# A decoder block whose rotary queries and keys are made as channels by tokens instead of being transposed

### What does this kernel compute?

```python
def rotary(t, positions):                      # t: (B, S, heads, 128)
    half = t.shape[-1] // 2
    inv_freq = ROPE_BASE ** (-jnp.arange(half, dtype=jnp.float32) / half)
    ang = positions.astype(jnp.float32)[:, :, None] * inv_freq
    cos = jnp.cos(ang)[:, :, None, :]
    sin = jnp.sin(ang)[:, :, None, :]
    t1 = t[..., :half].astype(jnp.float32)
    t2 = t[..., half:].astype(jnp.float32)
    out = jnp.concatenate([t1 * cos - t2 * sin, t1 * sin + t2 * cos], axis=-1)
    return out.astype(t.dtype)

def hybrid_mixer(h, positions, w_in, ...):
    proj = h @ w_in
    q, k, v, g_ret, c_val, c_gate, gate_r, gate_c = jnp.split(proj, _in_splits(), axis=-1)
    q = rotary(q.reshape(B, S, RET_HEADS, RET_DK), positions)
    k = rotary(k.reshape(B, S, RET_HEADS, RET_DK), positions) * (RET_DK ** -0.5)
    ret = retention_chunkwise(q, k, v)         # scores = q k^T * decay, causal
    ret = jax.nn.silu(g_ret) * head_group_norm(ret, ret_gn_gain)
    u = c_val * jax.nn.sigmoid(c_gate)
    u = causal depthwise convolution of u, 31 taps, + b_dw
    conv = jax.nn.silu(layer_norm(u, conv_ln_gain, conv_ln_bias)) @ w_pw2
    merged = jax.nn.sigmoid(gate_r) * ret + jax.nn.sigmoid(gate_c) * conv
    return merged @ w_out
```

### What was edited?

The chunks q and k are multiplied with the weights stationary, so that each of their four banks holds the 128 channels of one head by 512 tokens. They are emptied straight into qT and kT. The angles, sines and cosines are made as 128 channels by 512 tokens, each frequency on two partitions, from positions that a DMA writes to all partitions, and the sign of the sine's second half is turned. The rotation multiplies each half of the partitions by the sine into the other half of the partitions of a temporary, multiplies the whole by the cosine and adds. The eight transposing jobs and their copies are gone, qT and kT move to another region, and so does ret_scores. The DMA of the positions is issued after the transposes of x.

```diff
--- before.py
+++ after.py
@@ -53,7 +53,7 @@
     causal = np.where((i >= j)[:, None, :], full, 0.0)
     inv_freq = ROPE_BASE ** (-np.arange(P // 2) / (P // 2))
     cols = [causal.reshape(P, -1), full.reshape(P, -1), np.eye(P),
-            np.tile(inv_freq, (P, 1)), np.tile(np.arange(P), (P, 1))]
+            np.tile(np.tile(inv_freq, 2)[:, None], (1, P // 2)), np.tile(np.arange(P), (P, 1))]
     return np.concatenate(cols, axis=1).astype(np.float32)
 
 
@@ -149,14 +149,13 @@
         W = 145 * KB
         hT_hi, hT_lo = at("hT_hi", [P, KD, T], R[0], F32R), at("hT_lo", [P, KD, T], R[1], F32R)
         sub_raw = at("sub_raw", [P, 2, P], R[1])
-        ret_scores = at("ret_scores", [P, 2, NB, T], R[2])
+        ret_scores = at("ret_scores", [P, 2, NB, T], R[1])
         cv_v, cv_s, cv_y, cv_t = (at(f"cv_{n}", [P, T], R[6] + (8 + 2 * i) * KB) for i, n in enumerate("vsyt"))
         squares = at("squares", [P, KD, T], R[6])
         y_hi, y_lo = at("y_hi", [P, KD, T], R[6], F32R), at("y_lo", [P, KD, T], R[7], F32R)
         x1_tmp, x1_junk = at("x1_tmp", [P, NB, D], R[6]), at("x1_junk", [P, NB, D], R[7])
-        qT, kT = at("qT", [P, RET_HEADS, T], R[1]), at("kT", [P, RET_HEADS, T], R[1] + 8 * KB)
         ada_acc2 = at("ada_acc2", [P, 4 * D], R[2])
-        qk = at("qk", [P, NB, QKV], R[2])
+        qT, kT = at("qT", [P, RET_HEADS, T], R[2]), at("kT", [P, RET_HEADS, T], R[2] + 8 * KB)
         x1 = at("x1", [P, NB, D], R[2])
         ada_w = at("ada_w", [P, ADA_BUFS, 2 * D], R[3])
         ada_q = at("ada_q", [P, 2 * ADA_BUFS, D], R[3])
@@ -167,9 +166,10 @@
         gate_tmp = at("gate_tmp", [P, NB, NC], R[5])
         conv_gate = at("conv_gate", [P, NB, D], R[5])
         glu = at("glu", [P, KD, PAD + T], R[6])
-        ang, cos_, rest, sin_ = (at(n, [P, NB, P // 2], R[5] + (8 + i) * KB)
+        pos_i = at("pos_i", [P, T], R[5] + 14 * KB, I32)
+        ang, cos_, rest, sin_ = (at(n, [P, T], R[5] + (8 + 2 * i) * KB)
                                  for i, n in enumerate(("ang", "cos_", "rest", "sin_")))
-        rot_tmp = at("rot_tmp", [P, 2, QKV // 2], R[5])
+        rot_tmp = at("rot_tmp", [P, RET_HEADS, T], R[5])
         retn = val
         conv = at("conv", [P, KD, T], R[7])
         ada_acc1 = at("ada_acc1", [P, 2 * D], R[7])
...
@@ -257,7 +255,7 @@
         causal = tab[:, 0:HP].rearrange("p (h i) -> p h i", h=RET_HEADS)
         decay = tab[:, HP:2 * HP].rearrange("p (h i) -> p h i", h=RET_HEADS)
         ident = tab[:, 2 * HP:2 * HP + P]
-        inv_freq = tab[:, 2 * HP + P:NT - P]
+        inv_freq = tab[:, 2 * HP + P:2 * HP + P + 1]
         iota = tab[:, NT - P:NT]
 
         acts_dram = nc.dram_tensor("acts_dram", [TILES, P, TD], F32, kind="Internal").ap()
@@ -315,7 +313,7 @@
         JOB_BANK = {job: n % 4 for n, job in enumerate(jobs)}
         jobs += [("ada", i) for i in range(2 * NB)]
         JOB_BANK |= {("ada", i): i % 2 for i in range(2 * NB)}
-        later = [("mean", 0), ("var", 0)] + [("rot", i) for i in range(2 * NB)]
+        later = [("mean", 0), ("var", 0)]
         for pair in range(RET_HEADS // 2):
             heads = (2 * pair, 2 * pair + 1)
             if pair:
@@ -401,8 +399,8 @@
             ada_first(KD - 1)
             for u in range(1, SLOTS):
                 weight_unit(u)
-            sp.dma_start(pos_i, positions[0].rearrange("(b p) -> p b", p=P),
-                         allow_slow_non_contiguous=True).then_inc(pos_in, 16)
+            job_is_ready(sp, "xT", 2 * NB - 1)
+            sp.dma_start(pos_i, positions[0].partition_broadcast(P)).then_inc(pos_in, 16)
             done = 0
             for u in range(SLOTS, UNITS):
                 while done < min(ADA_QUARTERS, 6 * (u - SLOTS + 1)):
@@ -662,14 +660,14 @@
                         dst = glu[:, 4 * n + i, PAD:PAD + T]
                         act.wait_ge(glu_zero, 1)
                     elif kind in ("q", "k"):
-                        dst = qk[:, i, NC * (kind == "k"):NC * (kind == "k") + NC]
+                        dst = (qT if kind == "q" else kT)[:, i]
                     elif kind == "v":
                         dst = val[:, i, cols_n]
                     elif kind == "g":
                         dst, func = ret_gate[:, i, cols_n], ACT.Silu
                     elif kind == "gate_r":
                         dst, func = gate_tmp[:, i], ACT.Sigmoid
-                        act.wait_ge(rotated, NB)
+                        act.wait_ge(rotated, 2)
                         if n:
                             act.wait_ge(gate_used, i + 1)
                     else:
@@ -716,12 +714,6 @@
                     for t in range(KD):
                         act.wait_ge(centered, t + 1)
                         act.activation(squares[:, t], conv[:, t], ACT.Square).then_inc(squared, 1)
-            for n in range(2 * NB):
-                b, half = divmod(n, 2)
-                job_is_ready(act, "rot", n)
-                act.activation((kT if half else qT)[:, :, b * P:(b + 1) * P],
-                               job_bank("rot", n).rearrange("p (a b) -> p a b", a=RET_HEADS),
-                               ACT.Copy).then_inc(job_freed("rot", n), 1)
             U = 2 * CH["pw", 0]
             weight_high(U + 2)
             ret_copy(0)
@@ -888,7 +880,7 @@
 
                 ch, half = divmod(u, 2)
                 kind, n = chunks[ch]
-                tokens_stationary = kind not in ("c_gate", "c_val", "query")
+                tokens_stationary = kind not in ("c_gate", "c_val", "q", "k", "query")
                 token_hi, token_lo = (y_hi, y_lo) if kind == "pw" else (hT_hi, hT_lo)
                 pe.wait_ge(w_low, u + 1)
                 for i in range(4):
@@ -970,14 +962,7 @@
             mm.then_inc(job_ready, 1)
             unit(2 * CH["gate_c", 0] + 1)
             chunk("gate_c", 1)
-            for n in range(2 * NB):
-                b, half = divmod(n, 2)
-                pe.wait_ge(rotated, b + 1)
-                transposes(("rot", n), [qk[:, b, (RET_HEADS * half + h) * P:(RET_HEADS * half + h + 1) * P]
-                                        for h in range(RET_HEADS)])
-
-            for n in range(2 * NB):
-                job_is_read(pe, "rot", n)
+            pe.wait_ge(rotated, 2)
 
             def head_products(h):
                 for j in range(NB):
@@ -1183,10 +1168,8 @@
                                          op0=ALU.mult, op1=ALU.add).then_inc(ada_used, 1)
 
             dve.wait_ge(pos_in, 16)
-            st.do(dve.tensor_copy(pos_f, pos_i))
-            for b in range(NB):
-                st.inc(dve.tensor_scalar(ang[:, b], inv_freq, pos_f[:, b:b + 1], None, ALU.mult))
-            st.wait()
+            st.do(dve.tensor_copy(rest, pos_i))
+            st.do(dve.tensor_scalar(ang, rest, inv_freq, None, ALU.mult))
             st.do(dve.tensor_scalar(rest, ang, float(1 / (2 * np.pi)), ROUND_MAGIC, ALU.mult, ALU.add))
             st.do(dve.tensor_scalar(rest, rest, ROUND_MAGIC, None, ALU.subtract))
             for part in (TURN_1, TURN_2, TURN_3):
@@ -1194,7 +1177,8 @@
             dve.tensor_scalar(ang, ang, SIN_LIMIT, -SIN_LIMIT, ALU.min, ALU.max).then_inc(angles, 1)
             dve.wait_ge(angles, 1)
             st.do(dve.scalar_tensor_tensor(out=rest, in0=ang, scalar=-1.0, in1=ang, op0=ALU.mult, op1=ALU.max))
-            dve.tensor_scalar(rest, rest, -1.0, float(np.pi / 2), ALU.mult, ALU.add).then_inc(angles, 1)
+            st.do(dve.tensor_scalar(rest, rest, -1.0, float(np.pi / 2), ALU.mult, ALU.add))
+            dve.tensor_scalar(ang[P // 2:P], ang[P // 2:P], -1.0, None, ALU.mult).then_inc(angles, 1)
 
             def glu_product(n):
                 for i in range(4):
@@ -1225,23 +1209,18 @@
             conv_pass(1)
 
             dve.wait_ge(sines, 2)
-            for i in range(4):
-                bank_is_read(dve, CH["k", 0], i)
-            for b in range(NB):
-                heads = qk[:, b].rearrange("p (h s d) -> p h s d", s=2, d=P // 2)
-                first, second = heads[:, :, 0], heads[:, :, 1]
-                cos_b, sin_b = (v[:, b].unsqueeze(1).broadcast_to([P, 2 * RET_HEADS, P // 2]) for v in (cos_, sin_))
-                t0, t1 = (rot_tmp[:, i].rearrange("p (h d) -> p h d", d=P // 2) for i in range(2))
-                st.inc(dve.tensor_tensor(t0, second, sin_b, ALU.mult))
-                st.inc(dve.tensor_tensor(t1, first, sin_b, ALU.mult))
+            low, high = slice(0, P // 2), slice(P // 2, P)
+            all_heads = [P // 2, RET_HEADS, T]
+            for n, (kind, rows) in enumerate((("q", qT), ("k", kT))):
+                for i in range(4):
+                    bank_is_read(dve, CH[kind, 0], i)
+                for dst, src in ((low, high), (high, low)):
+                    st.inc(dve.tensor_tensor(rot_tmp[dst], rows[src],
+                                             sin_[src].unsqueeze(1).broadcast_to(all_heads), ALU.mult))
                 st.wait()
-                st.inc(dve.tensor_tensor(first, first, cos_b, ALU.mult))
```

(11 more changed lines are left out.)

### What does the profiler show before the change?

The page is one execution under the profiler, slowest core; times in us unless marked ns, Lnnn a source line. Parts: engine busy times, 40 slices in busy tenths (PEclk is TensorE's granted clock), DMA queues, the critical chain, the costliest instruction groups (busy, mean ns, idle before and its releaser), DMA issues.

```text
span 1831.4 us, 27647 instructions
## 1 busy us (share of the span) xinstructions
PE 1726.6 (94%) x8723; PEld 1524.7 (83%) x8723; DVE 1437.7 (79%) x2485; ACT 641.6 (35%) x882; POOL 911.8 (50%) x555
## 2 busy tenths in 40 slices
PE   2999999989869999999999999998999999999994
PEld 2787888768758899999999999998788888888883
DVE  5889999537553958999689999950788888888888
ACT  3333233342232243333434444433333333333332
POOL 1443445532333257777766666665344444444441
PEclk9999999989979999999999999999999999999997
DMA  8762322212212267878879999998999999999993
GB/s 339 270 238 82 114 92 92 69 52 79 112 46 85 89 195 254 288 242 263 284 247 326 340 336 346 339 345 272 318 353 352 352 352 361 355 344 358 356 354 133
DMA packets 314624, 449.93 MB, mean 246 GB/s; under 512 B 16296, under 2 KB 229544, under 8 KB 313549
## 3 DMA queue, kind: packets, MB, share of 16 engines
q1 hardware_dynamic: 276560, 311.48, 49.6%
q0 software_dynamic: 36864, 134.23, 21.1%
q10 hardware_dynamic: 1150, 3.61, 0.5%
HBM read 396.83 MB, written 52.43 MB: 245 GB/s over the span
## 4 chain that ended last, share of the span: by engine, by line
PE 47%; DVE 2%; DMA 1%; ACT 0%; issue 0%; POOL 0%; SPq 0%; DVEq 0%; ACTq 0%
PE ps L880 14%; PE ps L881 14%; PE ps L882 14%; PE ps L1055 5%; DMA tile_raw<-in_peer_uT 1%; DMA tile_raw<-in_peer_v 0%; DVE out_buf L1620 0%; DVE ps L1569 0%; DVE out_buf L1607 0%; DVE x L1609 0%; POOL tile_lo L526 0%; DVE hot L1497 0%; ACT tile_hi L797 0%; DVE tile_lo L1574 0%; DVE pairsT L1486 0%
## 5 line engine op out<-in xcount | busy, mean ns | idle before, releaser
L797 ACT ACTIVATE tile_hi<-tile_raw 128x1024 fp32r<-128x1024 f32 x256 | 271.3, 1060 | 708.3 <-PE ps L882 699.8
L526 POOL TENSOR_TENSOR tile_lo<-tile_raw,tile_hi 128x1024 fp32r<-128x1024 f32 x128 | 306.7, 2397 | 194.5 <-ACT tile_hi L797 194.2
L498 POOL TENSOR_TENSOR w_lo<-w_raw,w_hi 128x2048 fp32r<-128x2048 f32 x44 | 204.2, 4642 | 383.3 <-ACT w_hi L632 383.3
L533 POOL DMA_INDIRECT gathered<-in_peer_v,expert_v x128 | 220.6, 1723 | 280.5 <-DVE ps L1569 237.3
L880 PE MATMUL ps<-hT_hi,tile_hi 128*128 128x384 f32 x1024 | 348.3, 340 | 5.8 <-POOL tile_lo L526 4.8
L882 PE MATMUL ps<-hT_hi,tile_lo 128*128 128x384 f32 x1024 | 343.2, 335 | 0.0
L881 PE MATMUL ps<-hT_lo,tile_hi 128*128 128x384 f32 x1024 | 343.0, 335 | 0.0
L880 PE MATMUL ps<-tile_hi,wt_hi 128*128 128x512 f32 x768 | 299.7, 390 | 6.0 <-DVE wt_lo L1550 6.0
L881 PE MATMUL ps<-tile_lo,wt_hi 128*128 128x512 f32 x768 | 299.5, 390 | 0.0
L882 PE MATMUL ps<-tile_hi,wt_lo 128*128 128x512 f32 x768 | 299.3, 390 | 0.0
L1574 DVE TENSOR_TENSOR tile_lo<-tile_raw,tile_hi 128x1024 fp32r<-128x1024 f32 x128 | 156.9, 1226 | 68.0 <-ACT tile_hi L797 68.0
(11 more groups left out here) (221 smaller groups left out, 2811.3 us busy)
## 6 DMA issues: line engine op xcount, KB each, us to landing
tile_raw<-in_peer_uT SPq DMA_DIRECT2D x128, 512.0 KB, 5.4
tile_raw<-in_peer_v SPq DMA_DIRECT2D x128, 512.0 KB, 7.5
w_raw<-in_w_in SPq DMA_DIRECT2D x28, 1024.0 KB, 5.2
acts_dram<-acts SPq DMA_DIRECT2D x128, 192.0 KB, 3.7
routes_dram<-stage SPq DMA_DIRECT2D x48, 512.0 KB, 7.0
acts_in<-acts_dram SPq DMA_DIRECT2D x128, 192.0 KB, 7.0
routes_in<-routes_dram SPq DMA_DIRECT2D x64, 384.0 KB, 7.2
ada_q<-in_w_ada SPq DMA_DIRECT2D x32, 512.0 KB, 7.9
```

What stands on the lines that cost most here:

```text
L498: pool.tensor_tensor(w_lo[:, u % SLOTS], w_raw[:, u % SLOTS], w_hi[:, u % SLOTS].bitcast(F32), ALU.subtract).then_inc(w_low, 1)
L526: pool.tensor_tensor(by_k(tile_lo[:, raw % 2]), tile_raw[raw], by_k(tile_hi[:, raw % 2].bitcast(F32)), ALU.subtract).then_inc(tile_low, 1)
L533: pool.indirect_dma_start(out=gathered[slot], out_offset=None, in_=table, in_offset=bass.IndirectOffsetOnAxis(ap=index, axis=0)).then_inc( ...
L797: act.activation(by_k(tile_hi[:, raw % 2]), tile_raw[raw], ACT.Copy).then_inc(tile_high, 1)
```

### How long did it take before?

| what | value |
|---|---|
| median of three runs | 1833.23 us |
| the profiled execution, its own time | 1833.22 us |
| span of the profiled execution | 1831.4 us |
| mean granted TensorE clock | 0.978 |
| TensorE busy | 1726.6 us, 94% |
| VectorE busy | 1437.7 us, 79% |
| ScalarE busy | 641.6 us, 35% |
| GpSimd busy | 911.8 us, 50% |
| granted clock, 345 to 368 us | 1.00 |
| granted clock, 368 to 400 us | 0.79 |

### Did it help?

New time over old: 0.9972, so close to no change.

The changed kernel takes 1825.5 us, the median of 20 runs, against 1833.28 us before, the median of 20. The ratio is 0.9972, with a 95% interval from 0.9962 to 0.9983. The runs of the changed kernel fall into two groups. Fourteen lie between 1823.7 and 1829.5 us (their median is 1825.1) and six between 1834.4 and 1837.0 us (1835.4), so the median of all gains 7.8 us and the ratio, which counts all runs, only 5.1 us. The kernel before has one group, from 1831.8 to 1834.4 us. A profile of the faster group is under the experiments.

A forecast was written before the change was run, and what follows sets the result against it. TensorE was taken to bound this part almost everywhere. 12 us won at the pointwise product's start less 3.5 us of stall at the mean left 8.5 us through to the end: 1825 us, range 1817 to 1832 us.

The forecast's parts named there:

- a gain at the head products: After the last gate product: head products start at 378.3 us, not 392.2, and the pointwise product at about 386.5; 12 us won.
- a smaller loss at the mean of the convolution: Where TensorE takes up the mean: VectorE comes 4.3 us later, a stall of 3.5 us.
- one of the two things said to hold the pointwise product: At the pointwise product: it needs the banks that ScalarE empties from 385.0 us on; no separate size given.
- VectorE's part: At the head products: the second head needs the banks that VectorE frees after y_lo; no separate size given.
- the sum of 12 us: Pointwise product starts at about 386.5 us instead of about 398.7, so 12 us are won.
- 0.8 us of slack: At the mean: VectorE ends the convolution at 320.2 us, TensorE takes up the mean at 321.0; more VectorE work becomes a stall.
- 2.5 were forecast: VectorE's angles ahead of the mean: they double to 512 columns, estimated 2.5 us more.
- eight passes of the rotation at 18.3 us: VectorE's rotation: eight passes of 2.29 us, 18.3 us, where 24 passes of about 0.7 us took 16.5.
- the strongest way to a slower time: VectorE: half-speed exchanges between partition halves (four times 2.3 us), two more 4.5 us holds; about 1839 us; chance of slower 0.09.
- The prediction's stall of over 17 us: At the mean, if exchanges run at half speed and collisions add two holds: stall over 17 us, time about 1839 us.
- the first GLU product would likely be caught: At 125.38 us, where it before just missed GpSimd's pass on w_lo: now likely held until that ends; no separate size.
- later collisions would fall away in turn: VectorE after the first GLU product: later collisions with GpSimd's passes fall away in turn; no separate size given.

### Why was the prediction right, and which of its steps were off?

The prediction was 1825 us, between 1817 and 1832 us, and faster with a chance of 0.77. The changed kernel takes 1825.5 us in the median of 20 runs, against 1833.28 us before. The sign and the size came out, and so did the two halves of the account, a gain at the head products and a smaller loss at the mean of the convolution. Not every step did: two terms of the sum were mis-sized, one of the two things said to hold the pointwise product did not hold it, and it was not foreseen that executions would split into two groups.

That the number came so close is in part luck. The prediction gave one time. The kernel has two, 1825.1 us in fourteen of the 20 runs (the faster group) and 1835.4 us in six (the slower group), and in those six it is 2 us slower than the kernel before. With more than half of the runs in the slower group the median would have been a loss. In the faster group errors of both signs cancel: 12 us won less 3.5 us of stall was forecast, which is 8.5 us; in a profile of that group 10.6 us were won and 1.6 us lost ahead of it, which is 9.0 us at the start of the pointwise product.

**The main cause.** The kernel is faster because TensorE no longer transposes q and k and no longer waits for ScalarE's copies of them. The kernel before with the transposes and copies alone left out takes 1822.23 us against 1833.35, 11.1 us less. Part of this is given back, because VectorE is later with the convolution that TensorE then has to wait for: 1.2 us of waiting in a profile of 1825.30 us, and 9.3 us in one of 1835.94 us. VectorE is late for two reasons. It has 3.8 us more work, 1.9 in the angles and 1.9 in the rotation, and some of its passes are held while GpSimd makes the low parts of the weights. With GpSimd kept out of the rotation (three low parts replaced by copies that ScalarE makes), the changed kernel takes 1822.66 us, with no wait, and all the gain is there.

The change also multiplies q and k the other way round, with the weights stationary. That costs TensorE nothing that the traces show: it is free for the mean at 321.3 us in the changed kernel, at 321.0 us in the kernel before, and at 321.4 us with the transposes alone left out.

**The gain at the head products.** The prediction let the head products start right behind the last gate product, held the second pair of heads back by VectorE and the pointwise product by ScalarE's eviction, and won 12 us. The start and VectorE's part were right. From the end of the last gate product to the start of the pointwise product the kernel before took 20.43 us. With the transposes alone left out it took 10.15 us, 10.3 us less, and in the faster profile of the changed kernel 9.83 us, 10.6 us less. TensorE waits 3.4 to 3.7 us for VectorE's first decayed scores, which VectorE makes when it is done with the low parts of the normalised convolution. ScalarE's eviction did not hold the pointwise product. It was over at 388.7 us in the faster profile, where that product starts at 389.8 us right behind the head products, and at 380.8 us against 388.8 us with the transposes alone left out, and TensorE waits for ScalarE in neither. What the sum of 12 us missed is the length of the second half of the head products: 4.1 us where the first half takes 2.3 us, with a granted clock of 0.54 to 0.61 from 386 to 390 us. The granted clock of the whole stretch, 376 to 402 us, still went from 0.74 to 0.93. That part of the gain is included, since the kernel before ran its head products behind a 7.5 us gap at a low clock: 6.52 us, and 4.55 us in an execution where the low stretch had ended sooner.

**The stall at the mean.** The prediction read only 0.8 us of slack there, and took VectorE 4.3 us later and the stall as 3.5 us. The slack was right. The single number was not: the stall was 1.2 us in the profile of the common executions and 9.3 us in that of the others. In the first, VectorE's last tap ends 2.2 us later than before. The angles take 1.9 us more (2.5 were forecast) and the rotation 1.9 us more (1.8), and 1.7 us come back, as the second GLU product is held for 1.2 us instead of 2.9. In the second it ends 10.3 us later, so its holds cost 6.5 us more than those of the kernel before. The prediction counted the change in the holds as nothing. The wait of 9.3 us also lets the granted clock fall to 0.73 between 330 and 340 us, and the mean's matmuls take 9.44 us instead of 7.03, so such an execution is 12.1 us late at the end of the gate product (390.4 against 378.3). This price of the clock was not in the sum. That such a delay goes through to the end was right for the most part: with twelve more passes of VectorE in the kernel before, about 10 us of work, TensorE waited 9.4 us and the kernel took 1843.59 us, 10.2 us more. In the faster profile 9.0 us are won at the start of the pointwise product, 9.5 us at the first copy of the expert scores and 7.9 us in the span; the stage of the experts, which the change does not touch, took 1.6 us longer there.

**The lengths of the passes.** The prediction put eight passes of the rotation at 18.3 us, and they took 18.7 us where nothing held them. Passes that read one half of the partitions and write the other take 2.30 us for 2048 elements, as much as a plain pass at 2.29 us. So the first half of the strongest way to a slower time, that these exchanges run at half speed, did not come. The second half, more holds, did in the slower profile: four passes are held for 4.3 us each, where in the kernel before it was two, and a third for 2.9 us. The prediction's stall of over 17 us in that case is four times 2.3 and two times 4.5, less the 0.8 us of slack; it leaves out the 4.3 us of its own forecast, with which the terms give 21.7 us and about 1843 us in place of 1839.

**The holds.** The prediction said that the first GLU product would likely be caught by GpSimd's pass at 125.4 us, and that later collisions would fall away in turn. The first is an open race that it took as likely lost: in the faster profile the product starts at 125.14 us, 0.28 us ahead, and in the slower one the pass before it starts at 125.78 us, 0.31 us behind, and is held for 4.3 us. What decided it between these two profiles lies before: the first pass of the angles, the cast of the positions, waits for the end of GpSimd's pass before that one, at 119.10 us in the faster and 120.18 us in the slower profile, and ends 0.28 us behind it in both. The second part was half right in the slower profile. The hold of the second GLU product, 2.9 us in the kernel before, is gone there. But the rotation starts 4.2 us later than in the faster one (217.16 against 213.01 us), and three of its passes are held instead of two, so the two profiles are 8.1 us apart at the last tap. With two small passes more among the angles, 0.92 us, all ten runs took 1833.1 to 1836.9 us, and the profile showed the hold at 125 us and a 9.1 us wait at the mean. Being behind GpSimd there is thus enough for the slower time. It is not shown to be the only way: with the angles 1.44 us shorter, two of ten runs were still near 1836 us.

The Trainium skill, in "SBUF — State Buffer", section "Who interferes with whom", says that a VectorE instruction with two SBUF inputs, or in a two-port mode, and a GpSimd instruction that reads SBUF shut each other out for a whole instruction, and that the one issued first wins. The traces agree: GpSimd's pass lasts 4.62 us, VectorE's passes behind it are held for up to 4.3 us, and where VectorE is first, GpSimd's pass lasts 6.48 us. The passes of the convolution, which have one operand in PSUM, stay at 0.66 us each beside GpSimd (58 in 38.3 us).

### What carries over to other kernels?

When work is taken from the engine that sets the time and given to one that is thought idle, look for the next place where the first waits for the second, and at its slack. Here 0.8 us of it was left, and the gain of 10.3 us was worth between 9.0 us and nothing at the start of the next product. Where VectorE and GpSimd both read SBUF, count the passes that start behind one of GpSimd's, and not only their lengths. If one of them starts close to such a start, the times may fall into two groups, as they did here with 0.3 us between the two starts. Look at the spread of the times, and read a profile of each group.

### What did the runs show of the hardware that was not expected?

- In two executions of the same kernel VectorE came 0.28 us ahead of a GpSimd pass and 0.31 us behind it, and they took 1825.3 and 1835.9 us. 0.92 us of added work moved the median from 1825.5 to 1835.0 us.
- GpSimd's lateness was handed to VectorE by a hold. In the five profiles of the changed kernel and its variants with that cast, the cast ended 0.27 to 0.29 us behind GpSimd's pass, wherever that pass ended between 119.10 and 120.18 us.
- The hold goes both ways. GpSimd's 4.62 us pass took 6.54 us where a VectorE pass had begun just before it, and 6.48 us beside the GLU product.
- A wait of 9.3 us on TensorE brought the granted clock to a mean of 0.76 in 320 to 330 us and 0.73 in 330 to 340 us; a wait of 1.2 us left it at 1.00. The slower matmuls added 2.4 us to the wait.
- The stage of the experts, from the start of ScalarE's first split tile to the end of the last output product, took 1164.9 us before, 1166.5 and 1166.4 us in the faster and the slower profile of the changed kernel, but 1164.5 us with GpSimd kept out of the rotation. Its code is the same in all of them, and what moves it by 2 us is not known.
